# Two orders in a two-block transformer kernel: which weights go into which tile, and when VectorE copies a head's sums

**Profile.** How to read it: one execution, slowest core, us unless ns; L and a number is a source line. 1 busy time by engine, 2 the same in 40 slices (tenths; PEclk the granted TensorE clock), 3 DMA queues, 4 the chain that set the end, 5 groups by cost and what they waited for, 6 DMA issues and landing times.

```text
span 1781.5 us, 24945 instructions
## 1 busy us (share of the span) xinstructions
PE 1667.1 (94%) x10359; PEld 1072.6 (60%) x10359; DVE 753.2 (42%) x1468; ACT 540.3 (30%) x957; POOL 91.0 (5%) x103
## 2 busy tenths in 40 slices
PE   7889989789999998999999999899999969999997
PEld 5437544459966677888888887344654753333333
DVE  1115333574362245554554552385434552222225
ACT  1234222532241223442442431550443311111111
POOL 0000000000000000010110100000000011000003
PEclk9987999989999999999999999899999979999999
DMA  7630130010040432324214141201030468999976
GB/s 225 158 88 1 36 130 1 1 48 4 4 143 35 154 119 85 113 77 142 94 49 130 36 143 53 95 2 47 1 108 35 158 230 304 391 398 371 375 292 236
DMA packets 126936, 227.60 MB, mean 128 GB/s; under 512 B 26252, under 2 KB 79126, under 8 KB 122728
## 3 DMA queue, kind: packets, MB, share of 16 engines
q1 hardware_dynamic: 115068, 203.24, 32.5%
q0 software_dynamic: 5728, 12.63, 1.9%
q10 hardware_dynamic: 6028, 10.14, 1.6%
HBM read 266.84 MB, written 21.01 MB: 162 GB/s over the span
## 4 chain that ended last, share of the span: by engine, by line
PE 87%; ACT 4%; DVE 4%; issue 2%; DMA 2%; ACTq 1%; SPq 0%; DVEq 0%; POOLq 0%
PE bank L382 17%; PE bank L387 10%; PE bank L389 10%; PE bank L388 10%; PE bank L3358 9%; PE bank L1336 5%; PE bank L3381 5%; PE bank L1508 3%; PE bank L654 2%; PE bank L631 2%; PE bank L2829 1%; PE bank L3339 1%; PE bank L1553 1%; PE bank L644 1%; PE bank L1450 1%
## 5 line engine op out<-in xcount | busy, mean ns | idle before, releaser
L382 PE MATMUL bank<-hT,w 128*128 128x512 f32 (+4 forms) x640 | 208.8, 485 | 19.6 <-DMA w<-in_w_in 9.7
L387 PE MATMUL bank<-h_hi,cut 128*128 128x512 f32 x464 | 184.2, 397 | 3.5 <-DVE h_lo L450 3.5
L388 PE MATMUL bank<-h_lo,cut 128*128 128x512 f32 x464 | 181.1, 390 | 0.0
L389 PE MATMUL bank<-h_hi,cut 128*128 128x512 f32 x464 | 181.0, 390 | 0.0
L382 PEld LDWEIGHTS bank<-hT,w 128*128 128x128 f32 (+3 forms) x640 | 100.0, 182 | 120.9 <-issue 98.5
L1995 DVE TENSOR_TENSOR cut<-w,cut 128x1024 fp32r<-128x1024 f32 x94 | 110.6, 1221 | 30.5 <-ACT cut L1988 30.5
L1336 PE MATMUL bank<-hT,w 128*128 128x512 f32 x224 | 104.5, 613 | 14.8 <-ACT x_res L1349 14.8
L1988 ACT ACTIVATE cut<-w 128x1024 fp32r<-128x1024 f32 x94 | 94.0, 1048 | 68.4 <-PE bank L389 65.0
L387 PEld LDWEIGHTS bank<-h_hi,cut 128*128 128x128 f32 x464 | 87.5, 189 | 23.2 <-DVE h_lo L450 3.6
L388 PEld LDWEIGHTS bank<-h_lo,cut 128*128 128x128 f32 x464 | 87.5, 189 | 19.7 <-issue 1.7
L389 PEld LDWEIGHTS bank<-h_hi,cut 128*128 128x128 f32 x464 | 87.5, 189 | 18.2
(11 more groups left out here) (553 smaller groups left out, 2635.3 us busy)
## 6 DMA issues: line engine op xcount, KB each, us to landing
wd<-in_w_exp_down SPq DMA_DIRECT2D x48, 1024.0 KB
w<-in_w_exp_gate SPq DMA_DIRECT2D x48, 512.0 KB, 9.4
w<-in_w_exp_up SPq DMA_DIRECT2D x48, 512.0 KB, 10.8
w<-in_w_up SPq DMA_DIRECT2D x22, 1024.0 KB, 7.6
slot_out<-n_h ACTq DMA_DIRECT2D x22, 512.0 KB
w<-in_w_in SPq DMA_DIRECT2D x5, 2048.0 KB, 7.9
w<-in_w_in SPq DMA_DIRECT2D x9, 1024.0 KB, 9.9
w<-in_w_out SPq DMA_DIRECT2D x4, 2048.0 KB, 8.0
```

Of the source, the lines that this page charges most:

```text
L382: i = pe.matmul(out, lhs(k), rhs(k), start=(k == 0), stop=(k == n - 1))
L387: pe.matmul(out, lhsT[0], rhs[0], start=start, stop=False)
L388: pe.matmul(out, lhsT[0], rhs[1], start=False, stop=False)
L389: return pe.matmul(out, lhsT[1], rhs[0], start=False, stop=stop)
```

**Starting point.**

- median of three runs: 1777.57 us
- profiled execution: 1783.25 us, span 1781.5 us
- TensorE busy: 1667.1 us (94%)
- VectorE busy: 753.2 us (42%)
- ScalarE busy: 540.3 us (30%)
- mean granted TensorE clock: 0.966
- chain that ended last: TensorE 87%, ScalarE 4%, VectorE 4%, DMA 2%
- idle of TensorE ahead of L382 for a weight tile: 9.7 us

**Reference program.**

```python
# first block
q = rmsnorm(q.reshape(b, s, G, R, dh), q_norm_g) * (dh ** -0.5)          # q = h @ w_in[:, queries], 8 heads of 64
kc = rmsnorm(compress_blocks(k_c, cmp_pe_k, cmp_w1_k, cmp_w2_k), k_norm_g)
vc = compress_blocks(v_c, cmp_pe_v, cmp_w1_v, cmp_w2_v)                   # gelu(flat @ w1) @ w2; w1 is 2048 x 256
...
# second block: index scores select the keys, q and k are normed per head
idx_logits = jnp.einsum('bqhd,bsd->bqhs', iqb, ik_f) * IDX_DIM ** -0.5
score = jnp.einsum('bqhs,bqh->bqs', jax.nn.relu(idx_logits), iwb * IDX_HEADS ** -0.5)
_, idx = lax.top_k(score, topk)
```

**Patch.** In the first block the queries' weights are loaded ahead of the second first-layer matrix of the compression. They so take the tile that the first head's weights held, and that matrix takes the tile of the gate rows' weights. TensorE does the first query head ahead of the first layers. In the second block VectorE copies the sums of head n ahead of scaling head n - 1.

```diff
--- before.py
+++ after.py
@@ -1007,14 +1007,15 @@
         i = pe.transpose(b[:, t * 24:(t + 1) * 24], M.gate_rows[:, t * P:(t + 1) * P], K.c("ident")[0:24, 0:24])
     i.then_inc(*done(S_.pe, "nsa", "gate"))
 
-    b, before = K.take("banks", "nsa", "hidden")
-    v1 = [K.place["weights", "nsa w1", j][:, :].rearrange("p (m n) -> p m n", m=16) for j in range(2)]
-    wj = [M.win[:, j, :, :, :].rearrange("p g n m -> p (g n) m") for j in range(2)]
-    pe.wait_ge(before, at("nsa", "window pad"), [at("weights", "nsa w1", j) for j in range(2)], at("nsa", "window", 1, NG - 1))
-    for k in range(CB // 2):
-        for j in range(2):
-            i = pe.matmul(b[j * DH:(j + 1) * DH, 0:CHID], wj[j][:, :, k], v1[j][:, k, :], start=(k == 0), stop=(k == CB // 2 - 1))
-    i.then_inc(*done(S_.pe, "nsa", "hidden", frees=[("weights", "nsa w1", j) for j in range(2)]))
+    def first_layers():
+        b, before = K.take("banks", "nsa", "hidden")
+        v1 = [K.place["weights", "nsa w1", j][:, :].rearrange("p (m n) -> p m n", m=16) for j in range(2)]
+        wj = [M.win[:, j, :, :, :].rearrange("p g n m -> p (g n) m") for j in range(2)]
+        pe.wait_ge(before, at("nsa", "window pad"), [at("weights", "nsa w1", j) for j in range(2)], at("nsa", "window", 1, NG - 1))
+        for k in range(CB // 2):
+            for j in range(2):
+                i = pe.matmul(b[j * DH:(j + 1) * DH, 0:CHID], wj[j][:, :, k], v1[j][:, k, :], start=(k == 0), stop=(k == CB // 2 - 1))
+        i.then_inc(*done(S_.pe, "nsa", "hidden", frees=[("weights", "nsa w1", j) for j in range(2)]))
 
     v = K.place["weights", "nsa q"][:, :].rearrange("p (k r g d) -> p k r g d", k=KD, r=NR, g=NG)
     pe.wait_ge(at("weights", "nsa q"))
@@ -1023,6 +1024,8 @@
         pe.wait_ge(before)
         sums(pe, b[:, :], lambda k: v[:, k, r, :, :].rearrange("p g d -> p (g d)"), lambda k: hT[:, k, :], KD).then_inc(
             *done(S_.pe, "nsa", "head", 2 + r, frees=[("weights", "nsa q")] if r == NR - 1 else []))
+        if r == 0:
+            first_layers()
         if r:
             head_sum_tensor(pe, K, M, 1 + r)
         if r == NR - 2:
@@ -1202,13 +1205,13 @@
             sp.dma_start(M.x2[0:DH, j, g, :], src).then_inc(*K.landed(M.shift, "nsa", "even", j, g))
             sp.dma_start(M.x2[DH:P, j, g, 0:S - 1], src[:, 1:S]).then_inc(
                 *K.landed(M.shift, "nsa", "odd", j, g) if (j, g) != (1, NG - 1) else K.landed(M.shift, "nsa", "shifted"))
-    load_first_layer(1)
 
     def q_parts(t):
         v = t[:, :].rearrange("p (k r g d) -> p k r g d", k=KD, r=NR, g=NG)
         return [(v[:, :, r, g, :], w_in[:, :, COL_Q + (g * NR + r) * DH:COL_Q + (g * NR + r + 1) * DH])
                 for r in range(NR) for g in range(NG)]
     load(("weights", "nsa q"), q_parts)
+    load_first_layer(1)
 
 
 
@@ -2679,9 +2682,9 @@
         head_norm_vector(dve, K, M, n, dst[:, f, :], gain)
 
     for n in range(8):
+        head_raw_vector(dve, K, M, n)
         if n:
             normed(n - 1)
-        head_raw_vector(dve, K, M, n)
         side.fill(DSA_FILL)
     normed(7)
     for t in range(TT):
```

**Predicted.** Both places the change touches were taken as bound by TensorE, standing still only because of order. First block 11 plus second block 13.5 made 24.5 us off 1777.6, so 1753 us, range 1745 to 1764.

**Outcome.** The kernel now needs 1.3% less time.

With the change the kernel takes 1753.68 us (median of four runs, 1751.56 to 1755.66); before it took 1777.24 us (median of four, 1771.57 to 1778.25). The ratio is 0.9874, with a 95% interval of 0.985 to 0.9898: 22.4 us less, between 18.1 and 26.7 (by the medians 23.6). The two profiled executions are 27.6 us apart (1783.25 and 1755.66 us), so their difference is not the change's alone.

A forecast was written before the change was run, and what follows sets the result against it.

The forecast's parts named there:

- first term: First block: the queries' weights in the earlier tile remove TensorE's 9.71 us wait and slower matmuls behind it; about 11 us.
- The second block's term: Second block's heads: copying the bank ahead of the scaling removes three waits (7.5 us) and slower matmuls (6.3); about 13.5 us.
- The clock behind a wait: Second block: heads behind the waits run in 10.10, 8.83 and 8.80 us at a lower granted clock, not 7.13; 6.3 more.
- One cost: If the clock dips elsewhere, some of the 8 us of slow matmuls stay; that makes 1761 us.
- The strongest way to a slower kernel: First-layer matrix lands late, next block's weights come late, ScalarE's order keeps second-block gaps; about 1782 us; slower 0.02.
- the forecast of 24.5: Whole kernel: both blocks' gains together, 11 + 13.5 = 24.5 us off 1777.6, or 1753 us.

**Why the prediction was right in the total, and wrong in its first term.**

The main cause of the gain is that TensorE no longer waits in front of query and key heads, most of it in the second block. There the order of two VectorE operations alone took the stretch of the heads from 91.1 us (89.7 in one of five executions) to 77.0, and with only that part changed the kernel ran 12.0 us faster by the medians (1776.8 to 1764.9) and 9.6 us by the ratio (7.1 to 12.1). The first block's part alone gave 7.7 us by the medians (to 1769.2) and 5.9 by the ratio (3.2 to 8.7).

**The second block's term was right in its cause, and in its size for the heads' stretch.** The prediction said that a head waits for the bank of the head in front of it, because VectorE copies that bank only after a scaling that hangs on ScalarE, and that three waits (7.5 us) and the slower matmuls behind them (6.3 us) would go. It put the part at 13.5 us. All three waits went, the heads that took 10.10, 8.83 and 8.80 us take 7.13, and the stretch is 14.1 us shorter. As a gain of the whole kernel 13.5 was somewhat too much: with this part alone the interval by the ratio ends at 12.1 us, and the attention behind the heads took 1.6 us longer. That it was the bank, and not the late copy as such, is shown by the kernel with five index scores behind a head instead of six: a round then takes seven of the eight banks, VectorE's order is the old one, and the waits and the slow matmuls are gone as well (77.9 us for the stretch, 12.6 us less in all by the ratio).

**The clock behind a wait was rightly counted.** In the matmuls behind the first of these waits, and in the stretch with the second wait and the head behind it, the granted clock was below 1.00; without the waits it is 1.00 throughout the heads. Busy times by stretch, kernel before (columns: PE, PEld, DVE, ACT, POOL busy, then granted TensorE clock, DMA share, GB/s):

```profile
1126.40:1137.00 10.60, 10.60 (x18) 4.43 (x18) 3.24 (x6) 4.26 (x8) 0.51 (x1) 0.72 0.01 2
1137.00:1156.00 19.00, 14.31 (x45) 5.73 (x45) 6.54 (x10) 10.67 (x16) 0.29 (x1) 0.91 0.24 83
```

The heads' whole stretch of the kernel after:

```profile
1089.60:1166.70 77.10, 77.06 (x217) 33.65 (x218) 48.48 (x106) 43.27 (x61) 2.62 (x5) 1.00 0.24 83
```

The mean of 0.72 comes from two levels, 1.2 and 2.4 GHz. Within the head that took 10.10 us, kernel before:

```profile
1128.00:1130.00 2.00, 2.00 (x4) 0.69 (x3) 1.68 (x4) 1.85 (x4) 0.51 (x1) 0.50 0.00 0
1134.00:1136.00 2.00, 2.00 (x6) 0.84 (x5) 0.00 (x0) 0.00 (x0) 0.00 (x0) 1.00 0.00 0
```

The Trainium skill, page "TensorE: Matmul & The Clock Gate", Part 1, says that the clock gate's events in traces showed these two levels and none between (a third, it adds, comes only when three cores of a die run dense matmuls; here one runs). The trace agrees: this head ran partly at 0.50 and partly at 1.00. So a wait saved was worth close to twice its length: 14.1 us for 7.5.

**The step that failed is the size of the first block's term.** The prediction read a wait of 9.71 us for the queries' weights off one execution, added 2 us for the matmuls behind it, and put the part at 11 us. The mechanism is right: with the weights in the earlier tile and one query head ahead of the first layers there is no wait at all. But in four other executions whose first block was the old one, the wait was 4.33, 4.17, 4.00 and 3.93 us, and the stretch from the first layers' start to the last query head's sum took 42.2 to 42.7 us instead of 48.5. Against the 36.8 us after, the part is worth 5.4 to 5.9 us in those four, and the kernel with this part alone measured 5.9 us (3.2 to 8.7) by the ratio. The profile of the kernel before had a warning: its execution took 1783.25 us where the median is 1777.57. The surplus of 5.7 us is about the surplus of that stretch (48.5 less 42.2 to 42.7).

Why that landing was late is only read from traces, not shown by an experiment. In the late execution GpSimd issued the read of the 2 MB bias table at 78.36 us, 0.4 us ahead of the queries' eighth and last transfer, which took 11.7 us to land. In the four others the bias table's read was issued 0.5 to 0.7 us behind that transfer, which took 6.0 to 6.4 us.

**One cost was named, but stood at nothing in the sum.** The prediction said that if the clock dips elsewhere, some of the 8 us of slow matmuls stay, and gave 1761 us for that case. The clock did dip elsewhere: the attention behind the second block's heads got slower. From its first score matmul to the first projection behind it, it took 51.8 us in every kernel with the old order and six scores (five traces), 53.4 with only the second block's part, 53.0 with five scores, and 54.1 with both parts. The instructions are the same, but the granted clock is lower there: 0.97, 0.97 and 0.94 instead of 1.00. The kernel after, from its first score matmul, and a stretch within:

```profile
1221.80:1281.00 59.20, 54.30 (x355) 40.04 (x357) 24.50 (x88) 26.87 (x85) 2.50 (x5) 0.94 0.07 20
1233.00:1240.00 7.00, 7.00 (x42) 5.39 (x39) 2.69 (x10) 3.04 (x10) 0.00 (x0) 0.68 0.00 0
```

So 1.2 to 2.3 us of the 14.1 are given back. All three kernels without the second block's waits show the dip, and none of the five executions with them does; what sets it was not tried.

**The strongest way to a slower kernel did not come true.** It had the first-layer matrix land late, the next block's weights come late, and ScalarE keep the gaps. The matrix landed before the query head was over (first layers start at 78.64 us, no idle time), no matmul of the kernel after waited for a weight tile, and the waits in the second block are gone.

**What the sum leaves open.** Usual executions give 5.4 to 5.9 plus 14.1 minus 2.3, so 17.2 to 17.7 us, and the two parts measured alone add up to 15.5 us by their ratios and 19.6 by their medians. Both parts together measured 22.4 us, with an interval that begins at 18.1. The traces show where most of the other 5 us lie: in two stretches whose code the change leaves alone.

The first runs from the start to the first block's gate transposes. They were over at 73.4 to 73.7 us in all three traces of the kernel before, and at 70.2 to 71.6 us in the five of changed kernels, of which the one with both parts was the latest: 1.7 to 2.0 us of the gain. Two of those five have the whole first block as it was, so the first block's part is not the reason; two of the three traces of before were taken on another chip than the changed kernels with one part. Of the difference 1.6 us lie in the 32 matmuls that start at 31 to 34 us. Timeline of TensorE, kernel before (a second profiled execution), then with only the second block changed:

```profile
33.10 15.60 PE L382 MATMUL bank<-hT,w 128*128 128x512 f32 x32 [2.31 <-ACT vs L1076]
31.80 14.00 PE L382 MATMUL bank<-hT,w 128*128 128x512 f32 x32 [2.01 <-ACT vs L1076]
```

The second stretch lies behind the second block's attention, from its first projection to the matmuls on gla_kt. It took 32.3 and 32.0 us in two executions of the kernel before, where TensorE waited 0.92 and 0.59 us for the small transfer gla_small and the 48 matmuls behind it took 22.23 and 22.56 us, and 29.7 us after, without that wait and with 20.87 us for the 48 matmuls. Timeline of TensorE, kernel before (the same second execution), then kernel after:

```profile
1301.13 2.27 PE L2788 MATMUL bank<-glr,gla_small 16*128 16x512 f32 x4 [0.92 <-DMA gla_small<-in_gla_out_norm_g]
1282.97 1.98 PE L2791 MATMUL bank<-glr,gla_small 16*128 16x512 f32 x4
```

This one is not tied to the change: the kernel before took 29.9 us there in its first profile, and the one with five scores took 31.7. What makes either stretch longer or shorter was not tried. A third stretch, from the start of the first attention to the second block's heads, took 968.2 to 975.4 us over the eight traces, but with both parts 973.4, no less than in two of the three executions of the kernel before (973.3 and 970.8), so it explains none of the rest. That the forecast of 24.5 came so near is thus partly luck: a first term too large by 5 to 6 us, and a dip of 2.3 us left out, stand against gains in stretches that the prediction did not speak of.

**What to carry to other kernels.**

Count how many buffers of a ring one round of a loop takes: when the count equals the ring, the next round waits for the reader of this round's first buffer, so put that reader ahead of work that hangs on other engines, or take one buffer fewer. An early load of weights pays only if the engine also has work for them ahead of the tile that is now late. Before a wait on a transfer goes into a sum, compare the profiled execution's time with the median, and profile once more, for the wait may be one landing's.

**What the runs showed of the hardware that was not expected.**

The same eight transfers of the queries' weights, issued in the same order, let TensorE go on after 3.93 to 4.33 us in four executions and after 9.71 us in one.

TensorE's clock is not gained for good by closing a gap: after the 77 us of heads and the 55 us of projections behind them, all at 1.00, attention itself ran at 0.94 to 0.97 instead of 1.00, and took 1.2 to 2.3 us longer.

In the second block's heads a logarithm (L560) and an exponential (L567) each had a table load of 1.28 us in front of them. The logarithm's was over before the sum that it waits for; the exponential's lies in the chain that made the heads wait. The Trainium skill, page "ScalarE: Activation LUTs", section "Table sets: the hidden batching unit", says that one set holds both functions, so that one load would do. The trace does not agree for this kernel: a load stands ahead of either function. Whether it can be made to was not tried. Timeline of ScalarE, kernel before:

```profile
1117.11 1.28 ACT L560 ACT_TABLE_LOAD   x1
1122.34 0.69 ACT L560 ACTIVATE dsa_tmp<-bank,consts 128x512 f32<-128x512 f32 x1 [3.95 <-PE bank L547]
1123.04 1.28 ACT L567 ACT_TABLE_LOAD   x1
1124.34 0.63 ACT L567 ACTIVATE dsa_tmp<-dsa_tmp 128x512 f32<-128x512 f32 x1
```
